# Decode and prompt step of a hybrid attention layer: loading order and small copies of the sample group's softmax

## The chip, the cores and the metric

One Trainium2 chip, all 8 cores. Each core runs the same program on its own part of the work, and no core waits for another. The metric is the device time in microseconds (us) of the slowest core. A profile is one execution; its span runs from the first to the last instruction of a core, and the page is that of the slowest core.

## The reference

One layer of a decoder, for a prompt of 1024 tokens and for 8 sample sequences of 4 new tokens each (model width 1024, heads of 64). Mixer A has 8 heads of forgetting attention (4 key/value heads), where a cumulative log-forget term is added to the logits. Mixer B has 8 heads of dilated window attention. Both read one projection of the normed input, and both go into one output projection. For the sample group the keys and values are in caches: A's in pages (4096 past positions), B's in a window buffer of 2048.

```python
# A, new tokens over the paged past and themselves
s = concat([q . k_past, q . k_new]) * ATTN_SCALE + c_query - c_key      # masked
p = softmax(s)
o = p[..., :past] @ v_past + p[..., past:] @ v_new
# B, new tokens over [window buffer ; new rows], three (window, dilation) branches
k_cat = concat([cache_win_k, bk]); v_cat = concat([cache_win_v, bv])
o = merge_branches([dilated_branch_sample(bq, k_cat, v_cat, w, d, ...) for (w, d) in branches])
# then
x = x + rmsnorm(concat([o_a, o_b]) @ w_out) * g      # output projection
# gated ConvFFN: w_up (1024 x 5632), causal width-3 convolution, gelu(a) * b, w_down (2816 x 1024)
# a gated per-layer embedding: sigmoid(rmsnorm(x) @ w_gate) * (p @ w_ple)
```

## The kernel before, in words

Each core takes 128 prompt rows (plus a halo of 2) and one sample sequence of 4 tokens. All of the order is written by hand: every engine has its own list of instructions, and semaphores hold the lists together. There is no planner; a wait in a list holds up everything behind it in that list.

The stages, in time: loading x and splitting it for the precise products (to about 36 us); the input projection, TensorE without a gap (to 179); the prompt's attention, in head pairs that are scored, biased, normalised, turned (transposed) and weighed (to about 225); the sample's attention (about 214 to 250); the output projection with `w_out` (to 264); `w_up`, convolution, `w_down` (to 390); the gate and the end (to 413).

In the sample's attention the scores of A's past come in 8 groups of 512 positions. `turn_keys(g)` (L798; its transposes are L808) transposes a group's keys in two halves into PSUM, ScalarE copies the first half (`copy_keys`, L1158) and VectorE the second (L1532), and `score_past(g)` (L814; L825, L828) multiplies them with the queries. In the list of TensorE stand `turn_keys(3)`, `score_past(2)`, then `score_window()` (L842; L850, L852), which scores B's window keys `kw_t`, and then `turn_keys(4)`, `score_past(3)`, `turn_keys(5)`, and so on to `score_past(7)`. B's softmax runs between these on VectorE and ScalarE: bias and row maximum, `row_max(1)` (L1592: four copies, one reduction and four scalings that bring the maximum over four partition groups together), the exponential, and `factor(1)` (L1192), which needs `row_max(1)`. B's probabilities meet the window's values `v_w` in L912 (four column groups of the PE array, side by side; the window has seven tiles) and the four new value rows `v_b[:4, NT - 1]` in L914. VectorE scales the result (`out_b`, L1660), TensorE brings the heads back (L928), and VectorE copies each head's 4 columns into `mix` (L1672). For A, the exponentials are turned (L921, L924) and multiplied with the past values `v_c` (L942), scaled (L1677), brought back (L1002) and copied into `mix` by ScalarE (L1224). `out_half(m, mixer)` (L982) is the output projection for half of the mixed rows; the halves of B for m = 0 and 1 stand around L1002, those of A after the wait for `mixed_a`. L961 is a whole weight tile.

Three queues load. SP issues, in this order: `v_win` (L436, 1792 KB, into `v_w`), once 12 of the 16 score units have been biased; `k_win` (L451, 1792 KB, into `kw_t`); 8 tiles of `w_out` (L444, 512 KB each); after the heads are mixed `w_ple` and the tiles of `w_up`, each into the slot of a used tile. GpSimd gathers the past by page table (L534): the log-forget values, keys in four chunks and values in four chunks of 1 MB each. The last key chunk is issued when `turn_keys(1)` is through, the last value chunk when `turn_keys(5)` is through; `turn_keys(6)` needs the former and L942 the latter (`v_loaded` 64). The small loads at the start and the constants are not touched.

Of the kernel before, what the change touches and what calls it, by code (L numbers as in the profile page):

```python
# [22 lines left out]
DEC_SEQ = 4  # L23
PAGE = 128
HEAD = 64
HEADS = 8
# [11 lines left out]
OWN = SEQ // CORES  # L38
HALO = 2
TOK = SEQ + DEC_SEQ  # L40
OWN0 = SEQ - OWN - HALO
T = HALO + OWN + DEC_SEQ
NT = SEQ // P + 1
# [12 lines left out]
WIN_TILES = 7  # L56
# [43 lines left out]
def build(nc, d):  # L100
# [3 lines left out]
    def sem(name):  # L104
        if name not in sems:
            sems[name] = nc.alloc_semaphore(name)
        return sems[name]
# [224 lines left out]
    with nc.Block() as block:  # L332
        @block.sync
        def _(sp):
# [97 lines left out]
                sp.dma_start(to[:], d[name]).then_inc(sem("tail_loaded"), 16)  # L432
            for u in range(TABLES, TABLE_LOADS):
                load_bias(u)
            sp.wait_ge(sem("biased"), UNITS - 4)
            sp.dma_start(v_w[:, :, :], d["v_win"]).then_inc(sem("v_win_loaded"), 16)  # L436

            def load_tile(i):
                kind, at, kn = tiles[i]
# [9 lines left out]
            sp.wait_ge(sem("keys_stored"), 16 * 2)  # L449
            sp.wait_ge(sem("small_built"), 7)  # L450
            sp.dma_start(kw_t[:, :, :], d["k_win"]).then_inc(sem("k_win_loaded"), 16)  # L451
            sp.wait_ge(sem("biased"), UNITS)
            for i in range(8):
                load_tile(i)
            sp.wait_ge(sem("mixed_a"), HEADS)
            sp.wait_ge(sem("mixed_b"), HEADS)
            sp.dma_start(w_ple[:, :, :], d["w_ple"]).then_inc(sem("ple_loaded"), 16)
            for i in range(8, len(tiles)):
                load_tile(i)
# [9 lines left out]
        def _(pool):  # L469
            nc.gpsimd.memset(q_halo[:, :], 0.0).then_inc(sem("halo_cleared"), 1)  # L470
            nc.gpsimd.memset(forget_halo[:, :], 0.0).then_inc(sem("halo_cleared"), 1)
            nc.gpsimd.memset(mean_of[:, :], 1.0 / D_MODEL)
            pool.wait_ge(sem("gains_loaded"), 16)
            for k in range(KT):
                pool.wait_ge(sem(input_loaded(k)[0]), input_loaded(k)[1])
# [117 lines left out]
            gather_values(3)  # L593


            pool.wait_ge(sem("mixed_a"), HEADS)
            pool.wait_ge(sem("mixed_b"), HEADS)
            pool.wait_ge(sem("tail_loaded"), 64)
            nc.gpsimd.tensor_copy(up[:, :, HALO + OWN:HALO + OWN + 2], state[:, :, :]).then_inc(sem("state_put"), 1)
            pool.wait_ge(sem("up_read"), UT)  # L600
# [4 lines left out]
        def _(pe):  # L605
# [302 lines left out]
            pe.wait_ge(sem("out_read"), PAIRS)  # L908
            for t in range(2):
                for c in range(4):  # L910
                    if 2 * c + t < WIN_TILES:
                        nc.tensor.matmul(pp[groups[c], 6, :], probs_b[:, t, groups[c]], v_w[:, 2 * c + t, :], start=(t == 0),  # L912
                                         stop=(t == 1))
            nc.tensor.matmul(pp[groups[3], 6, :], probs_b[:DEC_SEQ, 1, groups[3]], v_b[:DEC_SEQ, NT - 1, :],  # L914
                             start=False, stop=True).then_inc(sem("b_weighed"), 1)

            for i in range(2):
                pe.wait_ge(sem("a_exped"), i + 1)
# [76 lines left out]
                    .then_inc(sem("summed"), 1)  # L995


            pe.wait_ge(sem("mixed_b"), HEADS)
            out_half(0, 1)
            pe.wait_ge(sem("a_out"), 1)  # L1000
            for a in range(2):
# [1 line left out]
                                        start=True, stop=True)  # L1003
            last.then_inc(sem("a_back"), 1)
            out_half(1, 1)
            pe.wait_ge(sem("mixed_a"), HEADS)
            for m in range(KT):
                if m >= 3:
                    pe.wait_ge(sem("y_read"), m - 2)
# [47 lines left out]
        def _(act):  # L1057
# [134 lines left out]
            def factor(x):  # L1192

                act.wait_ge(sem(f"row_max{x}"), 4)
                nc.scalar.activation(soft[:, x, FACTOR:FACTOR + 1], soft[:, x, OWN_MAX:OWN_MAX + 1], ACT.Exp,
                                     bias=soft[:, x, MINUS_ALL:MINUS_ALL + 1]).then_inc(sem(f"factor{x}"), 1)
# [4 lines left out]
            for g in range(3, SLOTS // 4):  # L1201
                copy_keys(g)
                if g == 4:
                    act.wait_ge(sem("b_shift"), 1)
                    nc.scalar.activation(logits_b, logits_b, ACT.Exp, bias=soft[:, 1, MINUS_MAX:MINUS_MAX + 1],
                                         accum_out=soft[:, 1, DENOM:DENOM + 1]).then_inc(sem("b_exped"), 1)
                    factor(1)

            act.wait_ge(sem("a_shift"), 1)
# [8 lines left out]
            act.wait_ge(sem("a_turned"), 1)  # L1218
            nc.scalar.copy(probs_a[:, 0:4, :], pp[:, 0, :].rearrange("p (s q) -> p s q", q=P)).then_inc(sem("a_probs_act"), 1)
            act.wait_ge(sem("a_back"), 1)  # L1220
            for u in range(HEADS):
                r0 = u % 2 * HEAD
                c0 = u // 4 * 32 + u * DEC_SEQ
                nc.scalar.copy(mix[r0:r0 + HEAD, u // 2, HALO + OWN:T], pp[r0:r0 + HEAD, 2, c0:c0 + DEC_SEQ])\  # L1224
                    .then_inc(sem("mixed_a"), 1)


            def read_sub_layer(base, q, row):
# [55 lines left out]
        def _(dve):  # L1284
# [35 lines left out]
            def sample_values(c, to):  # L1320

                n = job_at[("V", c, NT - 1)]
                dve.wait_ge(sem("projected"), n + 1)
                nc.vector.tensor_copy(to, pp[0:DEC_SEQ, bank_of(n), 0:V_COLS[c]]).then_inc(sem("sample_added"), 1)
                dve.wait_ge(sem("sample_added"), 2 * c if c else 1)
                nc.vector.tensor_tensor(to, pp[32:PACK, bank_of(n), 0:V_COLS[c]], to, ALU.add).then_inc(sem("dve_evac"), 1)

            def sample_scaled(c):

                to = v_b[:DEC_SEQ, NT - 1, (c - 1) * V_COLS[c]:c * V_COLS[c]]  # L1330
                sample_values(c, to)
                wait_evacuated(dve, job_at[("V", c, NT - 1)])
                nc.vector.tensor_scalar(to, to, rstd[:DEC_SEQ, NT - 1:NT], None, ALU.mult).then_inc(sem("sample_added"), 1)
# [258 lines left out]
            def row_max(x):  # L1592

                dve.wait_ge(sem(f"soft_step{x}"), 1)
                for c in range(4):
                    last = nc.vector.tensor_copy(by_group[:, x, c:c + 1], soft[c * 32:(c + 1) * 32, x, OWN_MAX:OWN_MAX + 1])
                last.then_inc(sem(f"soft_step{x}"), 1)
                dve.wait_ge(sem(f"soft_step{x}"), 2)
                nc.vector.tensor_reduce(by_group[:, x, 4:5], by_group[:, x, 0:4], AX.X, ALU.max).then_inc(sem(f"soft_step{x}"), 1)
                dve.wait_ge(sem(f"soft_step{x}"), 3)  # L1600
                for c in range(4):
                    nc.vector.tensor_scalar(soft[c * 32:(c + 1) * 32, x, MINUS_ALL:MINUS_ALL + 1], by_group[:, x, 4:5], -1.0,
                                            None, ALU.mult).then_inc(sem(f"row_max{x}"), 1)
# [30 lines left out]
            nc.vector.tensor_scalar(soft[:, 1, MINUS_MAX:MINUS_MAX + 1], soft[:, 1, OWN_MAX:OWN_MAX + 1], -1.0, None,  # L1634
                                    ALU.mult).then_inc(sem("b_shift"), 1)
            copy_keys(4)
            row_max(1)
            for g in range(4, SLOTS // 4):
                if g + 1 < SLOTS // 4:
                    copy_keys(g + 1)  # L1640
                if g == SLOTS // 8:
                    dve.wait_ge(sem("past_scored"), SLOTS // 8)
                    nc.vector.tensor_reduce(group_max[:, 0:1], pp[:, 0, :], AX.X, ALU.max).then_inc(sem("a_step"), 1)
                if g == B_TURN:
                    weigh_denom(1)
                    dve.wait_ge(sem("b_turned"), 1)
                    nc.vector.tensor_copy(probs_b[:, :, :], pp[:, 5, 0:2 * P].rearrange("p (s q) -> p s q", q=P))\
                        .then_inc(sem("b_probs"), 1)
# [17 lines left out]
            dve.wait_ge(sem("a_step"), 6)  # L1666
            weigh_denom(0)
            dve.wait_ge(sem("b_back"), 1)
            for u in range(HEADS):
                r0 = u % 2 * HEAD  # L1670
                c0 = u // 2 * 32 + u * DEC_SEQ
                nc.vector.tensor_copy(mix[r0:r0 + HEAD, 4 + u // 2, HALO + OWN:T], pp[r0:r0 + HEAD, 4, c0:c0 + DEC_SEQ])\  # L1672
                    .then_inc(sem("mixed_b"), 1)
            scale(0, pp[:, 7, 2 * P:2 * P + 1])
            dve.wait_ge(sem("soft_step0"), 5)
            dve.wait_ge(sem("a_weighed"), 1)
# [252 lines left out]
```

## Time and profile before

| what | value |
|---|---|
| median of 3 runs (lowest, highest) | 417.81 us (416.4, 418.31) |
| the profiled execution, span of its slowest core (4) | 413.1 us |
| spans of the eight cores | 409.1 to 413.1 us |
| TensorE busy | 395.8 us (96%) |
| VectorE, ScalarE, GpSimd busy | 181.0, 138.1, 47.0 us |
| chain that ended last, by engine | PE 80%, DMA 11%, DVE 5% |
| DMA | 84.99 MB, mean 206 GB/s |

How to read it: PE is the matmul side of TensorE, PEld its weight loads, DVE is VectorE, ACT ScalarE, POOL GpSimd, SPq and POOLq the queues from which SP and GpSimd issue transfers. A busy time is a sum over the whole span, so the 96% say little about one stage; the idle time that stands before an instruction, and what ended it, says what it waited for. The time of the profiled execution is told on the page by its span; the runs' times are longer by what lies before the first and after the last instruction.

### The profile page before, as it was taken

The page shows a single profiled execution, that of the slowest core. Times are in us where ns is not written, and L with a number is a line of the kernel's source. Part 1 is how long each engine was busy: PE and PEld are TensorE (multiplying, and loading weights), DVE is VectorE, ACT ScalarE, POOL GpSimd, SP SyncE. Part 2 cuts the span into 40 slices and gives each one's busy share as a digit, 9 for nine tenths or more (in the row PEclk, how much of TensorE's full clock was granted, in tenths as well). Part 3 has the DMA queues.
Part 4 walks back from the last instruction along what each step waited for, and adds up shares of the span by engine and source line. Part 5 has one row for each costly group of instructions (what it writes and reads, how often), then busy time and mean ns, then how long its engine had stood idle before and what let it go on. Part 6 is the DMA issues. An engine that isn't in the chain of part 4 may idle for free.

```text
span 413.1 us, 8767 instructions; the slowest of 8 cores (409.1 to 413.1 us)
## 1 busy us (share of the span) xinstructions
PE 395.8 (96%) x3615; PEld 374.2 (91%) x3615; DVE 181.0 (44%) x563; ACT 138.1 (33%) x326; POOL 47.0 (11%) x85
## 2 busy tenths in 40 slices
PE   7799999999999999998998899899999999999986
PEld 7798999999999999776787658899999999999986
DVE  2574043033541111667882651376656556100174
ACT  3552776140030000355653324354333333211161
POOL 2330072030010002045211000000000000000000
PEclk9899999999999999998999999999999999999999
DMA  6957930415251239439999934999889888888501
GB/s 162 284 174 215 304 108 21 122 51 194 77 153 44 96 65 258 137 108 279 304 340 326 338 131 131 303 346 378 298 268 302 285 281 259 266 295 284 192 0 55
DMA packets 29175, 84.99 MB, mean 206 GB/s; under 512 B 3988, under 2 KB 11352, under 8 KB 27728
## 3 DMA queue, kind: packets, MB, share of 16 engines
q1 hardware_dynamic: 27408, 75.08, 56.8%
q0 software_dynamic: 1584, 9.34, 7.4%
q8 instruction: 29, 0.48, 0.5%
q14 instruction: 10, 0.08, 0.1%
q10 hardware_dynamic: 144, 0.02, 0.0%
HBM read 82.93 MB, written 1.49 MB: 204 GB/s over the span
## 4 chain that ended last, share of the span: by engine, by line
PE 80%; DMA 11%; DVE 5%; ACT 1%; issue 1%; SPq 1%; ACTq 0%; DVEq 0%
PE pp L961 34%; PE pp L609 27%; DMA x_in<-in_x_t 5%; DMA kw_t<-in_k_win 4%; PE pp L660 4%; PE pp L972 2%; PE pp L724 2%; PE pp L634 1%; DMA keep<-in_keep 1%; PE pp L779 1%; PE pp L942 1%; PE pp L753 1%; PE pp L982 1%; DMA w_raw<-in_w_kv 1%; DVE probs L1485 1%
## 5 line engine op out<-in xcount | busy, mean ns | idle before, releaser
L609 PE MATMUL pp<-w_hi,x_hi 128*128 128x256 f32 (+1 forms) x184 | 52.6, 286 | 2.4 <-DVE x_lo L1288 2.4
L609 PE MATMUL pp<-w_hi,x_lo 128*128 128x256 f32 (+1 forms) x184 | 52.6, 286 | 0.0
L609 PE MATMUL pp<-w_lo,x_hi 128*128 128x256 f32 (+1 forms) x184 | 52.5, 285 | 0.0
L609 PE MATMUL pp<-x_hi,w_hi 128*128 128x344 f32 (+1 forms) x144 | 46.6, 324 | 0.0
L609 PE MATMUL pp<-x_hi,w_lo 128*128 128x344 f32 (+1 forms) x144 | 46.0, 319 | 0.0
L609 PE MATMUL pp<-x_lo,w_hi 128*128 128x344 f32 (+1 forms) x144 | 45.9, 319 | 0.0
L961 PE MATMUL pp<-xg,table 128*128 128x134 f32 x368 | 43.5, 277 | 0.0
L961 PEld LDWEIGHTS pp<-xg,table 128*128 128x128 f32 x368 | 42.8, 189 | 0.0
L1269 ACT ACTIVATE conv<-up,taps 128x134 f32<-128x134 f32 x44 | 21.7, 498 | 49.3 <-DVE up L1721 49.3
L609 PEld LDWEIGHTS pp<-w_hi,x_hi 128*128 128x128 f32 x184 | 35.5, 193 | 2.7 <-DVE x_lo L1288 2.6
L1132 ACT ACTIVATE probs<-probs,neg_max 128x1024 f32<-128x1024 f32 (+1 forms) x16 | 15.0, 937 | 63.3 <-DVE neg_max L1475 63.3
L609 PEld LDWEIGHTS pp<-w_hi,x_lo 128*128 128x128 f32 x184 | 35.3, 192 | 0.0
L609 PEld LDWEIGHTS pp<-w_lo,x_hi 128*128 128x128 f32 x184 | 35.3, 192 | 0.0
L961 PE MATMUL pp<-xg,tw_l 128*128 128x134 f32 x288 | 34.0, 277 | 0.0
L961 PEld LDWEIGHTS pp<-xg,tw_l 128*128 128x128 f32 x288 | 33.4, 189 | 0.0
L1727 DVE SCALAR_TENSOR_TENSOR conv<-up,taps,conv 128x134 f32<-128x134 f32 x88 | 31.1, 354 | 2.7 <-ACT conv L1269 1.2
L1409 DVE TENSOR_TENSOR kp<-pp,rstd_bc 128x344 f32<-128x344 f32 (+1 forms) x18 | 9.3, 514 | 48.3 <-PE pp L609 48.3
L609 PEld LDWEIGHTS pp<-x_hi,w_hi 128*128 128x128 f32 x144 | 27.0, 188 | 0.8 <-issue 0.7
L609 PEld LDWEIGHTS pp<-x_lo,w_hi 128*128 128x128 f32 x144 | 27.1, 188 | 0.1
L609 PEld LDWEIGHTS pp<-x_hi,w_lo 128*128 128x128 f32 x144 | 27.1, 188 | 0.0
L1720 DVE TENSOR_TENSOR up<-pp,rs 128x130 f32<-128x130 f32 x44 | 12.9, 293 | 26.2 <-PE pp L961 26.1
L1069 ACT ACTIVATE w_hi<-w_raw 128x512 fp32r<-128x512 f32 (+1 forms) x24 | 13.9, 623 | 28.9 <-PE pp L609 25.6
(277 smaller groups left out, 674.8 us busy)
## 6 DMA issues: line engine op xcount, KB each, us to landing
table<-in_w_up SPq DMA_DIRECT2D x22, 512.0 KB, 6.3
tw_l<-in_w_up SPq DMA_DIRECT2D x16, 512.0 KB, 6.5
w_raw<-in_w_kv SPq DMA_DIRECT2D x20, 256.0 KB, 6.0
x_in<-in_x_rows SPq DMA_DIRECT2D x8, 512.0 KB, 9.7
table<-forget_rows SPq DMA_DIRECT2D x8, 512.0 KB, 11.1
table<-in_w_down SPq DMA_DIRECT2D x8, 512.0 KB, 4.6
x_in<-in_x_t SPq DMA_DIRECT2D x7, 514.0 KB, 7.7
table<-in_w_out SPq DMA_DIRECT2D x6, 512.0 KB, 22.0
```

The source lines that it names most:

```text
L609: ins = nc.tensor.matmul(out, a[p], b[q], start=first and part == 0, stop=last and part == 2)
L634: last = nc.tensor.matmul(pp[:PACK, bank, 0:V_COLS[m]], x_sample[:, k, :], w[m % 2][:, k, 0:V_COLS[m]], start=(k == 0 and w is w_hi), stop ...
L660: last = nc.tensor.matmul(pp[:, bank, 0:T], w_q_of(m)[:, k * P:(k + 1) * P], x_own[:, k, :], start=(k == 0), stop=(k == KT - 1))
L724: last = nc.tensor.matmul(pp[:, 2 * s + j // 2, j % 2 * 2 * P:(j % 2 + 1) * 2 * P], qp[half(s), m, HALO:HALO + OWN], kp[half(s), i, j * 2 ...
L961: last = nc.tensor.matmul(out, slot_of(i)[:, k, :], moving[:, k, :], start=(first and k == 0), stop=(last_part and k == kn - 1))
L972: ins = nc.tensor.matmul(pp[:, n - i, 0:T], slot_of(n)[:, k, :], xg[:, k, :], start=(k == 0), stop=(k == KT - 1))
L1069: nc.scalar.activation(w_hi[c % 2][:, 2 * i:2 * i + 2, 0:w], w_raw[:, n % 4, :, 0:w], ACT.Copy)\
L1132: nc.scalar.activation(row, row, ACT.Exp, bias=neg_max[:, u % 4:u % 4 + 1], scale=-1.0, accum_out=denom[:, u % 4:u % 4 + 1]).then_inc(sem( ...
L1269: nc.scalar.activation(conv[:, j % 6, :], up[:, j, 2:UW], ACT.Identity, scale=taps[:, 2, j:j + 1], bias=taps[:, 3, j:j + 1]).then_inc(sem( ...
L1409: nc.vector.tensor_tensor(kp[:, m, c0:c1], pp[:, bank_of(n), 0:c1 - c0], rstd_bc[:, c0:c1], ALU.mult)\
L1720: nc.vector.tensor_tensor(up[:, j, 0:HALO + OWN], bank[:, 0:HALO + OWN], rs[:, 1, 0:HALO + OWN], ALU.mult)
L1727: nc.vector.scalar_tensor_tensor(out=conv[:, j % 6, :], in0=up[:, j, tap:tap + T], scalar=taps[:, tap, j:j + 1], in1=conv[:, j % 6, :], op ...
```

## The change

On SP's queue `v_win` moves from before `k_win` to behind it, and both `v_win` and the `w_out` tiles now wait until `k_win` has landed. On VectorE `row_max(1)` moves from before to after the next `copy_keys`, and `factor(1)` on ScalarE one group on likewise. The new value rows are read as a full tile of 128 rows, which GpSimd clears at the start; the separate product of L914 goes, and the eighth place of the loop is taken by that tile. The eight copies of 4 columns each on ScalarE, and the eight on VectorE, become two copies each with strides, one for each half of the partitions; the counts of `mixed_a` and `mixed_b` that others wait for go from 8 to 2.

```diff
-            sp.wait_ge(sem("biased"), UNITS - 4)
-            sp.dma_start(v_w[:, :, :], d["v_win"]).then_inc(sem("v_win_loaded"), 16)
...
             sp.dma_start(kw_t[:, :, :], d["k_win"]).then_inc(sem("k_win_loaded"), 16)
+            sp.wait_ge(sem("k_win_loaded"), 16)
             sp.wait_ge(sem("biased"), UNITS)
+            sp.dma_start(v_w[:, :, :], d["v_win"]).then_inc(sem("v_win_loaded"), 16)
             for i in range(8):
                 load_tile(i)
-            sp.wait_ge(sem("mixed_a"), HEADS)
-            sp.wait_ge(sem("mixed_b"), HEADS)
+            sp.wait_ge(sem("mixed_a"), 2)
+            sp.wait_ge(sem("mixed_b"), 2)
...
+            nc.gpsimd.memset(v_b[:, NT - 1, :], 0.0).then_inc(sem("halo_cleared"), 1)
...
             for t in range(2):
                 for c in range(4):
-                    if 2 * c + t < WIN_TILES:
-                        nc.tensor.matmul(pp[groups[c], 6, :], probs_b[:, t, groups[c]], v_w[:, 2 * c + t, :], start=(t == 0),
-                                         stop=(t == 1))
-            nc.tensor.matmul(pp[groups[3], 6, :], probs_b[:DEC_SEQ, 1, groups[3]], v_b[:DEC_SEQ, NT - 1, :],
-                             start=False, stop=True).then_inc(sem("b_weighed"), 1)
+                    rows = v_w[:, 2 * c + t, :] if 2 * c + t < WIN_TILES else v_b[:, NT - 1, :]
+                    last = nc.tensor.matmul(pp[groups[c], 6, :], probs_b[:, t, groups[c]], rows, start=(t == 0), stop=(t == 1))
+            last.then_inc(sem("b_weighed"), 1)
...
                     nc.scalar.activation(logits_b, logits_b, ACT.Exp, bias=soft[:, 1, MINUS_MAX:MINUS_MAX + 1],
                                          accum_out=soft[:, 1, DENOM:DENOM + 1]).then_inc(sem("b_exped"), 1)
+                if g == 5:
                     factor(1)
...
-            for u in range(HEADS):
-                r0 = u % 2 * HEAD
-                c0 = u // 4 * 32 + u * DEC_SEQ
-                nc.scalar.copy(mix[r0:r0 + HEAD, u // 2, HALO + OWN:T], pp[r0:r0 + HEAD, 2, c0:c0 + DEC_SEQ])\
-                    .then_inc(sem("mixed_a"), 1)
+            for s in range(2):
+                blocks = pp[half(s), 2, 4 * s:4 * s + 96].rearrange("p (a c) -> p a c", c=48)[:, :, 0:16]
+                nc.scalar.copy(mix[half(s), 0:4, HALO + OWN:T].rearrange("p (a b) t -> p a b t", b=2),
+                               blocks.rearrange("p a (b e) -> p a b e", e=8)[:, :, :, 0:DEC_SEQ]).then_inc(sem("mixed_a"), 1)
...
                 to = v_b[:DEC_SEQ, NT - 1, (c - 1) * V_COLS[c]:c * V_COLS[c]]
+                dve.wait_ge(sem("halo_cleared"), 3)
...
             copy_keys(4)
-            row_max(1)
             for g in range(4, SLOTS // 4):
                 if g + 1 < SLOTS // 4:
                     copy_keys(g + 1)
                 if g == SLOTS // 8:
+                    row_max(1)
...
-            for u in range(HEADS):
-                r0 = u % 2 * HEAD
-                c0 = u // 2 * 32 + u * DEC_SEQ
-                nc.vector.tensor_copy(mix[r0:r0 + HEAD, 4 + u // 2, HALO + OWN:T], pp[r0:r0 + HEAD, 4, c0:c0 + DEC_SEQ])\
-                    .then_inc(sem("mixed_b"), 1)
+            for s in range(2):
+                blocks = pp[half(s), 4, 4 * s:4 * s + 160].rearrange("p (m c) -> p m c", c=40)
+                nc.vector.tensor_copy(mix[half(s), 4:, HALO + OWN:T], blocks[:, :, 0:DEC_SEQ]).then_inc(sem("mixed_b"), 1)
```

## Rows read from the trace of the kernel before

**Rows 1.** The cores' spans and mean granted TensorE clock.

```profile
core 2: 411.5 us, clock 0.996
core 3: 412.9 us, clock 0.996
core 4: 413.1 us, clock 0.992
```

**Rows 2.** The chain of waits, core 4: start us, us, what.

```profile
211.08 15.66 DMA kw_t<-in_k_win
```

**Rows 3.** Timeline of TensorE, core 4: start us, us, work [idle before <-releaser].

```profile
187.98 3.40 PE L724 MATMUL pp<-kp,qp 64*128 64x256 f32 x16 [1.36 <-DVE neg_max L1475]
...
226.79 1.50 PE L850 MATMUL pp<-kw_t,q_s_b 128*32 128x256 f32 x26 [1.19 <-DMA kw_t<-in_k_win]
...
233.72 1.06 PE L808 MATMUL pp<-ident,k_c 128*128 128x128 f32 x8 [0.84 <-ACT probs L1158]
...
238.79 1.92 PE L912 MATMUL pp<-v_w,probs_b 128*32 128x512 f32 x14
240.64 1.04 PE L914 MATMUL pp<-v_b,probs_b 4*32 4x512 f32 x2
...
243.76 1.93 PE L942 MATMUL pp<-v_c,probs_a 128*32 128x256 f32 x32
...
251.41 2.10 PE L982 MATMUL pp<-mix,table 128*128 128x134 f32 x16 [0.52 <-ACT mix L1224]
```

**Rows 4.** DMA issues, core 4: count, KB each, median us to landing.

```profile
v_w<-in_v_win SPq DMA_DIRECT2D x1, 1792.0 KB, 13.7
kw_t<-in_k_win SPq DMA_DIRECT2D x1, 1792.0 KB, 15.7
```

**Rows 5.** Stretches of core 4: engines' busy times; last three: clock, DMA share, GB/s.

```profile
220.00:222.00 2.00, 2.00 (x44) 1.79 (x44) 0.24 (x1) 1.02 (x4) 0.00 (x0) 1.00 0.97 343
240.00:242.00 2.00, 2.00 (x12) 0.52 (x7) 1.36 (x10) 1.68 (x7) 0.00 (x0) 1.00 0.43 176
```

**Rows 6.** Timeline of GpSimd, core 4: last key gather, last value gather.

```profile
218.97 1.02 POOL L534 DMA_INDIRECT k_c<-in_pool_k,row_ids  x1 [1.74 <-PE pp L808]
...
232.88 1.00 POOL L534 DMA_INDIRECT v_c<-in_pool_v,row_ids  x1 [12.89 <-PE pp L808]
```

**Rows 7.** Tile k_c, core 4, 218 to 220 us: the last key gather.

```profile
DMA to landing us min/median/max: 11.3/11.3/11.3
```

**Rows 8.** Tile v_c, core 1, 225 to 240 us: the last value gather.

```profile
DMA to landing us min/median/max: 10.0/10.0/10.0
```

**Rows 9.** Tile v_c, core 7, 225 to 240 us: the last value gather.

```profile
DMA to landing us min/median/max: 11.0/11.0/11.0
```

**Rows 10.** DMA queues, core 7, 241 to 242 us: packets, MB, share.

```profile
q1 hardware_dynamic: 95, 0.34, 83.2%
```

**Rows 11.** Timeline of TensorE, core 5.

```profile
239.68 1.93 PE L942 MATMUL pp<-v_c,probs_a 128*32 128x256 f32 x32 [0.15 <-DMA v_c<-in_pool_v,row_ids]
```

**Rows 12.** Timelines of TensorE and GpSimd, core 3.

```profile
226.60 1.50 PE L850 MATMUL pp<-kw_t,q_s_b 128*32 128x256 f32 x26 [0.78 <-DMA kw_t<-in_k_win]
243.57 1.93 PE L942 MATMUL pp<-v_c,probs_a 128*32 128x256 f32 x32
232.69 1.00 POOL L534 DMA_INDIRECT v_c<-in_pool_v,row_ids  x1 [12.44 <-PE pp L808]
```

**Rows 13.** Timelines of ScalarE and VectorE, core 4.

```profile
232.80 0.29 ACT L1195 ACTIVATE soft<-soft 128x1 f32<-128x1 f32 x1 [1.52 <-DVE soft L1602]
249.93 1.42 ACT L1224 COPY mix<-pp 64x4 f32<-64x4 f32 x8 [7.04 <-PE pp L1002]
241.79 0.75 DVE L1660 TENSOR_SCALAR out_b<-pp,soft 128x512 f32<-128x512 f32 x1 [0.44 <-PE pp L914]
```

**Rows 14.** Stretches of core 4, TensorE: busy (count), granted clock, DMA share, GB/s.

```profile
188.00:192.00 4.00, 4.00 (x24) 0.57 1.01 308
225.00:229.00 4.00, 2.81 (x67) 1.00 0.93 306
```

More of the change, by code:

```diff
@@ L593, in _ @@
             gather_values(3)
-            pool.wait_ge(sem("mixed_a"), HEADS)
-            pool.wait_ge(sem("mixed_b"), HEADS)
+            pool.wait_ge(sem("mixed_a"), 2)
+            pool.wait_ge(sem("mixed_b"), 2)
             pool.wait_ge(sem("tail_loaded"), 64)
@@ L995, in mean_squares @@
                     .then_inc(sem("summed"), 1)
-            pe.wait_ge(sem("mixed_b"), HEADS)
+            pe.wait_ge(sem("mixed_b"), 2)
             out_half(0, 1)
@@ L1005, in _ @@
             out_half(1, 1)
-            pe.wait_ge(sem("mixed_a"), HEADS)
+            pe.wait_ge(sem("mixed_a"), 2)
             for m in range(KT):
```

## The prediction

> **What bounds the kernel now.** I read the cores first: the run is as long as its slowest core, and core 4 (413.1 us) and core 3 (412.9) lead, with core 2 a step below them [rows 1]. The profiled execution's own time is that span of 413.1; the median of the three runs, 417.81, is 4.7 above it, and I leave those 4.7 as they are. Then the chain of waits. It gives 15.66 us to the landing of `kw_t` [rows 2], which looks like the prize of this change. The timeline of TensorE takes most of it back: while that transfer was in flight TensorE had other work (weighing, key turns), and it stood idle before `score_window` for 1.19 us only [rows 3]. So the chain says who was last, and the idle time says what is to be had. The same timeline shows every other thing the change can touch, in order: 0.84 idle before the key turn at 233.72, the small matmul of line 914 at 240.64, and 0.52 idle before line 982 at 251.41 [rows 3]. After that TensorE has no gap that a DMA makes, so what is saved by 251 us is saved at the end.
>
> **k_win first, v_win and w_out behind it.** Before, `v_win` stands on SP's queue ahead of `k_win`; they take 13.7 and 15.7 us, 1792 KB each [rows 4], while the DMA engines run at 343 GB/s [rows 5]. TensorE is free for the window keys at 226.79 - 1.19 = 225.6, that is 14.5 us after the issue at 211.08 [rows 2, 3]. Without `v_win` in front, 1.8 MB at 343 GB/s is 5.4 us; an estimate with start and completion is 9, bounds 5.4 and 15.7. I take 9 (landing near 220, against 225.6): the 1.19 goes. Behind the new wait on SP stand `v_win`, eight w_out tiles (4.2 MB), `w_ple` and the up tiles. `v_win` issued at 220 lands at 234 by its own 13.7; its reader starts at 238.79 [rows 3], at 236.6 if all the savings below came. The w_out tiles then flow until about (1.8 + 4.2 + two gathers of 1.05 MB) / 343 GB/s = 24 us after 222, so 246; the first is wanted past 246 and lands more than ten earlier, the last is read as the eighth. Neither is late. If k_win stays at 15.7, `v_win` is late, which is a rival below.
>
> **What is late next.** The past keys and values come by gathers from GpSimd's queue, gated by key turns: the last key gather starts at 218.97, the last value gather at 232.88 [rows 6]. The value gather (all of its 1 MB) must be in before line 942, at 243.76 [rows 3]. It is nearly late now: it took 10.0 us on core 1 and 11.0 on core 7 [rows 8, 9], and on core 5 TensorE already waits for it, 0.15 us [rows 11]. The longer ones are those that share the engines to the end: on core 7, SP's queue (q1) still moved 0.34 MB in a microsecond near its end [rows 10]; the key gather, in full traffic, took 11.3 [rows 7], while on core 4 the traffic had fallen to a 0.43 share by 240 [rows 5]. The change puts 1.8 MB of `v_win` ahead of w_out in that time, so w_out runs to 246 and the value gather never gets the engines alone: I take 11.1 on each core, bounds 10.0 and 11.7 (an estimate, 0.4 over the key gather).
>
> The Trainium skill (DMA: Bandwidth & Descriptors, "Issuing engines are not separate DMA queues") says that transfers of SP, ScalarE and GpSimd run on the same 16 engines and interleave, so a wait put on SP's queue moves a collision and removes none. The spread from 10.0 to 11.0 agrees [rows 8, 9]; by this rule the sum stays the one below, and with separate queues it would be the first rival's.
>
> The value gather is issued when the fifth key turn is through. That turn follows the window scores, so its issue moves by exactly the `kw_t` wait that goes, and by nothing of the later savings. Core 4: 232.88 - 1.19 + 11.1 = 242.79, against 243.76: line 942 starts 0.97 earlier. Core 3 waited 0.78 and issues at 232.7: 232.7 - 0.78 + 11.1 = 243.02 against 243.57, 0.55 earlier [rows 12]. A core without the wait moves nothing here or loses some tenths.
>
> **Small copies behind one more key copy.** `row_max(1)` on VectorE (nine small operations) holds up ScalarE's `factor(1)`, which waits 1.52 for it, and behind that on ScalarE the key copy for which TensorE waits 0.84 [rows 3, 13]. With both moved one group on, that copy runs at once. Those 1.5 us then stand before the next VectorE key copy instead: placing the operations in order with their present durations, the next turn is held about 0.2, so 0.84 - 0.2 = 0.64 is saved at the end of the key scores. The last key gather, if `v_win` slows it by up to 2 us (230.3 to 232.3), eats part of that. Both happen before line 942 and lie under the value gather.
>
> **New value rows as a full tile.** The pair of line 914 (1.04 us of TensorE) goes; its product becomes the fourth column group of a round in which three run side by side, which I price at 0 (bounds 0 and 0.6, one matmul's length; four side by side are what the first round shows by 14 matmuls in 1.92) [rows 3]. VectorE's `out_b` waits only 0.44 for line 914 and is then bound by its own small copies [rows 13], so 0.44 is what is felt. It too lies before line 942. The memset of the tile is one GpSimd operation more at the start, under an idle stretch that waits for x; the wait for it on VectorE comes some 80 us later. Both 0; if the cover were gone, some tenths on a queue that is not on the path.
>
> **Strided head copies.** The eight ScalarE copies take 1.42 us [rows 13], two of 64 x 16 elements about 0.4 (bounds 0.3 and 1.4; the present ones of 64 x 4 take 0.18 each, and four times the elements is still few). TensorE has `out_half(1, 1)` to do meanwhile, so of the 1.0 saved only its idle time counts: 0.52, on every core [rows 3]. It comes after line 942 and is the part that nothing hides. The VectorE copies end 3 us before their reader: 0. SP's `w_ple` and up tiles are released earlier by at least as much as TensorE, so they are no later than now.
>
> **The sum.** Core 4: 0.97 + 0.52 = 1.49, to 411.6. Core 3: 0.55 + 0.52 = 1.07, to 411.8. Core 2, which has no `kw_t` wait, stays below with anything from 0 up. The slowest is then 411.8, 1.3 less: 417.81 - 1.3 = 416.5 us. With 10.0 for the value gather core 3 gains 2.2, to 410.7 (415.4 us); with 11.7 it gains 0.5, to 412.4 (417.1 us).
>
> **Rivals.**
> *The value gather is not late* (chance 0.2). Then all the savings add: on core 4, 1.19 + 0.64 + 0.44 + 0.52 = 2.8; on core 3, 0.78 in place of 1.19 makes 2.4, to 410.5. 413.1 - 410.5 = 2.6: 415.2 us. It needs the gather to take at most 9.8 us on core 4 (from 231.69 to 241.5); the 10.0 of core 1 is close to that, the 11.0 of core 7 against it [rows 8, 9]. The Trainium skill (same page, "Anatomy of one DMA — SWDGE (gpsimd) path") has a fit of 2.0 us plus bytes over 436 GB/s, by which 1.05 MB would be in after 4.4 us and this rival would be sure; the 10.0 to 11.3 of the rows show that it doesn't hold with the engines shared.
> *The clock falls in the new wait* (0.1, the slower side). The wait for the gather would be 242.79 - 241.5 = 1.3 us. An idle stretch of 1.36 before 187.98 [rows 3], with other short ones ahead, was followed by four microseconds of a granted clock of 0.57, mostly the 1.2 GHz level: 4 x 0.43 = 1.7 us lost [rows 14]. Against it: with the 1.19 idle at 225.6 the clock stayed at 1.00 [rows 14]. It decides where the new gap has the effect of the one before 187.98 and not of the one at 225.6; core 3 then ends at 411.8 + 1.7 = 413.5, 0.4 later than the slowest now: 418.2 us.
> *k_win does not land sooner* (0.05). At its 15.7 it lands at 226.75 and `v_win` is issued then; sharing with the value gather it takes k_win's 15.7 too, to 242.5 against its reader at 238.79. Of these 3.7 us line 914 gives back 1.04 and line 982 0.52: 2.1 slower, 419.9 us. The point is a landing of k_win after 223, with 13.7 us more to the reader. Against it: the 5.4 us that 343 GB/s would need.
>
> **How the numbers follow.** My case has 0.6; the remaining 0.05 is for what I don't see. What a measurement of this kernel can tell from no change is about 0.5%, 2.1 us; the three runs alone span 1.9. The forecast of 1.3 lies inside it and passes it in one case in six; the first rival passes it in three of four: faster 0.25. Slower takes a part of the two slow rivals and the rest: 0.06. Same 0.69. The range takes 415.2 with half a microsecond below, and 418.2 on the other side: 414.7 to 418.3.
>
> **What would show it.** `kw_t` lands some 9 us after its issue, with no TensorE idle before line 850; the turn at 233.72 follows without a gap; line 914 is gone; a new idle time of 1 us or more before line 942, released by `v_c`; none before line 982. The prediction is wrong if line 942 starts with no wait for `v_c` (then faster), or if TensorE waits for `v_w` or a w_out tile, or if the granted clock falls near 243.

## The result and the profile after

The changed kernel takes 420.8 us (median of 16 runs, 418.28 to 424.33), the kernel before 417.73 beside it (16 runs): ratio 1.007, 95% interval 1.0048 to 1.0091. It is 0.7% slower, some 2.9 us; 416.5 was predicted, with 414.7 to 418.3 as range. (Comparisons leave out runs in which the cores of a die ran at a lower clock throughout, as all did on the chip that gave the 443 to 447 us below; where too few were left, no ratio is given.)

The cores first, answering [rows 1]: span and mean granted TensorE clock in the profiled execution. Before, the leading cores ended at 413.1.

```profile
core 1: 417.6 us, clock 0.979
core 3: 418.1 us, clock 0.975
core 4: 413.2 us, clock 0.996
core 6: 411.9 us, clock 0.996
```

Longer span goes with lower clock. As a trend that holds over the 16 runs taken core by core: cores with a mean clock of 0.994 or more have a mean span of 411.35 us, those of 0.970 to 0.982 one of 417.7. It isn't the whole of a core's span: core 5, not shown, took 417.5 at 0.988, and TensorE stood idle on it twice for 1.70 us (up to 221.3 and up to 229.6) where the profile shows nothing that it waited for. Such stretches come in every kernel, before the change too (0.6 us in the mean of the cores between 200 and 242, 0.8 after), and blur a comparison of single cores.

Then the chain of waits of core 3 (start us, us, what), where `kw_t` stood before [rows 2]:

```profile
220.28 12.53 DMA k_c<-in_pool_k,row_ids
232.81 12.27 DMA v_c<-in_pool_v,row_ids
245.12 3.64 PE pp L941 x32
250.27 3.57 PE pp L941 x32
```

`kw_t` is gone from the chain and the last two gathers stand in its place; behind them the 32 matmuls of line 941 (line 942 before) appear at nearly twice the 1.93 us that they took in [rows 3].

TensorE's timeline of core 3 (start us, busy us, line, operation, tiles, count, [idle before <- what ended it]), from the key turn on:

```profile
233.53 1.09 PE L809 MATMUL pp<-ident,k_c 128*128 128x128 f32 x8 [0.72 <-DMA k_c<-in_pool_k,row_ids]
...
238.64 1.49 PE L913 MATMUL pp<-v_w,probs_b 128*32 128x512 f32 x11
239.54 0.59 PE L913 MATMUL pp<-v_b,probs_b 128*32 128x512 f32 x1
...
242.04 1.08 PE L927 MATMUL pp<-same_row,out_b 128*128 128x32 f32 x8 [0.20 <-DVE out_b L1660]
245.12 3.64 PE L941 MATMUL pp<-v_c,probs_a 128*32 128x256 f32 x32 [2.01 <-DMA v_c<-in_pool_v,row_ids]
...
250.20 3.64 PE L941 MATMUL pp<-v_c,probs_a 128*32 128x256 f32 x32
...
254.99 0.53 PE L1001 MATMUL pp<-same_row,out_a 128*128 128x32 f32 x4
255.35 3.00 PE L981 MATMUL pp<-mix,table 128*128 128x134 f32 x24
```

The value rows' extra matmul pair is gone and the output projection runs on behind line 1001 without a gap: those edits did what they say. Ahead of line 941 stands a wait of 2.01 us for the last value gather. The same line on core 6:

```profile
242.84 1.93 PE L941 MATMUL pp<-v_c,probs_a 128*32 128x256 f32 x32 [1.43 <-DMA v_c<-in_pool_v,row_ids]
```

Same matmuls, same kind of wait, but 1.93 us. The difference is the clock. The stretches of core 3 (us, PE busy with count; then the other engines, granted clock, DMA share, GB/s), whole lines:

```profile
216.00:220.00 4.00, 4.00 (x62) 3.62 (x64) 2.27 (x9) 2.25 (x11) 0.44 (x3) 1.00 0.74 309
220.00:224.00 4.00, 4.00 (x92) 3.39 (x87) 1.57 (x4) 1.09 (x5) 1.02 (x1) 1.00 0.24 42
...
240.00:244.00 4.00, 2.91 (x25) 1.88 (x17) 3.01 (x15) 2.00 (x8) 0.00 (x0) 0.99 0.94 292
244.00:248.00 4.00, 2.88 (x28) 1.39 (x32) 0.00 (x0) 0.00 (x0) 0.00 (x0) 0.50 0.93 378
248.00:252.00 4.00, 4.00 (x32) 1.56 (x28) 0.33 (x2) 0.00 (x0) 0.00 (x0) 0.50 0.05 19
252.00:256.00 4.00, 4.00 (x37) 2.73 (x30) 0.48 (x1) 0.41 (x3) 0.03 (x1) 0.73 0.00 0
```

Two things are to be seen. From 244 the granted clock is 0.50, the 1.2 GHz level, for about ten microseconds. And at 220 to 224 the DMA engines move 42 GB/s where 343 had been typical [rows 5]: SP sits in its new wait for `k_win` with everything else behind it (`k_win` lands at 221.13 on this core, and `v_win` is issued only then). That is (343 - 42) x 4 us = 1.2 MB not moved, 3.5 us at 343 GB/s, and the traffic that shares the engines with the value gather ends near 248, where the prediction had 246.

What SP's queue (q1) moved on core 3 while the last value gather was under way (packets, MB, share), before (232.69 to 242.81) and after (232.81 to 245.08):

```profile
q1 hardware_dynamic: 607, 2.18, 62.5%
```

```profile
q1 hardware_dynamic: 808, 2.96, 67.0%
```

In the mean of the cores it is 2.0 MB before and 2.7 after, and the gather takes 10.3 us before and 12.0 after: 0.7 MB at 343 GB/s is 2.0 us, about the 1.7 that it grew by.

All cores, from TensorE's timelines (wait before line 941, then the time of its two groups of 32 matmuls; 1.93 is full clock, about 3.6 half):

| core | 0 | 1 | 2 | 3 | 4 | 5 | 6 | 7 |
|---|---|---|---|---|---|---|---|---|
| wait for `v_c`, us | 2.03 | 3.13 | 2.39 | 2.01 | 1.66 | 2.53 | 1.43 | 2.04 |
| first group, us | 2.51 | 3.64 | 3.22 | 3.64 | 3.50 | 3.38 | 1.93 | 3.64 |
| second group, us | 3.64 | 3.64 | 1.93 | 3.64 | 1.93 | 1.93 | 1.93 | 3.64 |

The mean wait is 2.15 us. The clock lost, as 24 us x (1 - mean clock of 236 to 260), is 1.7 to 5.0 us on seven cores, nothing on core 6, 2.9 in the mean. The stretch from the end of line 927 (928 before) to the start of line 1001 (1002 before) took 5.5 to 5.8 us on every core before (mean 5.59) and takes 7.0 to 13.0 now (mean 10.32): 4.7 us more, 2.15 of it the wait and the rest the clock (a little less than the 2.9, as part of the half clock falls into the wait). The mean span of the cores grew by 3.3 (411.3 to 414.6), so the change saves 1.4 around this place.

### The profile page after: what moved, and what is told of

It is laid out like the page before. It is cut to its first block, busy times and chain, and to the rows that moved or that the text cites. A ratio compares the mean times of both kernels' runs of the same rounds, so it can differ in the third digit from the quotient of the medians.

```text
span 418.1 us, 8759 instructions; the slowest of 8 cores (411.9 to 418.1 us)
## 1 busy us (share of the span) xinstructions
PE 400.5 (96%) x3615; PEld 377.3 (90%) x3615; DVE 179.8 (43%) x557; ACT 137.0 (33%) x320; POOL 47.7 (11%) x86
## 4 chain that ended last, share of the span: by engine, by line
PE 83%; DMA 9%; DVE 4%; issue 2%; ACT 1%; DVEq 0%; ACTq 0%; POOLq 0%
PE pp L960 33%; PE pp L610 32%; PE pp L661 4%; DMA k_c<-in_pool_k,row_ids 3%; DMA v_c<-in_pool_v,row_ids 3%; DMA x_in<-in_x_t 3%; PE pp L971 2%; PE pp L725 2%; PE pp L941 2%; PE pp L635 1%; PE pp L754 1%; PE pp L981 1%; PE pp L780 1%; DVE probs L1475 1%; DVE probs L1485 1%
## 5 line engine op out<-in xcount | busy, mean ns | idle before, releaser
L1718 DVE TENSOR_TENSOR up<-pp,rs 128x130 f32<-128x130 f32 x44 | 12.9, 294 | 26.1 <-PE pp L960 26.0
## 6 DMA issues: line engine op xcount, KB each, us to landing
table<-forget_rows SPq DMA_DIRECT2D x8, 512.0 KB, 11.8
```

The costliest lines, as they stand in the source:

```text
L1718: nc.vector.tensor_tensor(up[:, j, 0:HALO + OWN], bank[:, 0:HALO + OWN], rs[:, 1, 0:HALO + OWN], ALU.mult)
```

## The experiments

The theory to test (C): the order of SP's loads makes the last value gather longer, TensorE waits for it, and behind the wait the clock falls. The rivals: the wait alone costs what is lost and the clock is a by-product (W); the other edits, not the order, bring TensorE to a gather that is no later than before (O); any late gather does it, whatever made it late (G). Four of the kernels ran first on another chip: 446.47 us with the filler, 447.34 the order alone, 444.27 without the order, 443.0 with the early gather, against 445.47 for the kernel before. These gave no ratios and are not argued from; their expectations stand ahead of those of the repeats.

**TensorE kept busy through the wait.** The changed kernel with matmuls of constants, whose product nobody reads, ahead of line 941's wait; 16 of them first:

```
             last.then_inc(sem("b_back"), 1)
+            for _ in range(16):
+                nc.tensor.matmul(pp[:, 5, 0:P], ones[:, :], ones[:, :], start=True, stop=True)
             pe.wait_ge(sem("v_loaded"), 64)
```

> The changed kernel with 16 full 128x128 matmuls into a free PSUM bank put ahead of the wait for the last value gather; their product is read by nobody. Theory C (the clock): what the change loses is the granted clock that falls in that wait and stays at 1.2 GHz through line 941 and on; with TensorE fed for about 2.2 us of the 1.4 to 3.1 us wait the clock stays at 1.00, both groups of line 941 take 1.93 us on nearly every core, the slowest core ends 3 to 4 us earlier than in the changed kernel, 416.5 to 418. Theory W (the wait): the late landing of the gather alone makes the loss and the clock is a bystander; the filler then changes nothing or adds what it outlasts the wait by, 420.5 to 421.5.

> The changed kernel with 16 full 128x128 matmuls into a free PSUM bank put ahead of the wait for the last value gather; their product is read by nobody. Theory C (the clock): what the change loses is the granted clock that falls in that wait and stays at 1.2 GHz through line 941 and on; with TensorE fed for about 2.2 us of the 1.4 to 3.1 us wait the clock stays at 1.00, both groups of line 941 take 1.93 us on nearly every core, the slowest core ends 3 to 4 us earlier than in the changed kernel, 416.5 to 418. Theory W (the wait): the late landing of the gather alone makes the loss and the clock is a bystander; the filler then changes nothing or adds what it outlasts the wait by, 420.5 to 421.5.

> The changed kernel with the 16 filler matmuls ahead of the wait for the last value gather. Theory C: 0.5 to 0.8% below the changed kernel on the same chip (0.998 to 1.003 of the kernel before), though the gather lands no sooner. Theory W: level with the changed kernel or above it.

> The changed kernel beside the one with the filler, on one chip. Theory C: 1.004 to 1.010 of the kernel before, both groups of line 941 lengthened on most cores.

Measured: ratio 1.0007 (0.9978 to 1.0037); repeated on another chip as h1_filler 1.0025 (0.9993 to 1.0057), where the unmodified change, h0_changed, had 1.0046 (1.0019 to 1.0073). The 0.2% between the two is less than the 0.5 to 0.8 that was expected, and the intervals overlap. The clock behind the filler was 1.00 on all cores of both runs (it fell once ahead of it, on core 3 of the first run, at a wait of 2.17 us for `k_c`). TensorE's timeline of core 6 in the repeat (the 16 matmuls are two each in the trace):

```profile
244.28 3.82 PE L931 MATMUL pp<-ones 128*128 128x128 f32 x32
248.03 1.93 PE L943 MATMUL pp<-v_c,probs_a 128*32 128x256 f32 x32
```

Line 943 (941 in the change) takes 1.93 and there is no wait; the stretch is 9.19 us on every core, against 10.32 in the change. But the filler outlasts the landing by 0.8 to 1.7 us (3.2 and 4.4 on the two cores that had waited for `k_c`), so it charges more for the wait than the wait did. So a shorter one, nine matmuls:

> The changed kernel with 9 filler matmuls (about 2.0 us by the 3.58 us that 16 took) ahead of the wait for the last value gather, so that they end with or before its landing on most cores, where 16 outlasted it by 0.8 to 1.7 us. Theory C: the clock stays at 1.00 on nearly all cores and the stretch from the end of the heads' way back to line 1001 falls from a mean of 10 us to about 8, that is the 5.6 of before and the wait of 2.3: 1.000 to 1.003 of the kernel before, 0.3 to 0.5% under the changed kernel. If only unbroken work up to the landing holds the clock, it falls on half the cores and the gain is half.

Measured: 1.0000 (0.9974 to 1.0026). TensorE's timeline of core 6:

```profile
242.84 2.25 PE L931 MATMUL pp<-ones 128*128 128x128 f32 x18
245.89 1.93 PE L943 MATMUL pp<-v_c,probs_a 128*32 128x256 f32 x32 [0.80 <-DMA v_c<-in_pool_v,row_ids]
```

The gather is as late as in the change (11.7 to 13.0 us, with up to 1.09 us of wait left behind the filler), TensorE is held up at least as long, but mostly with work, and line 943 takes 1.93 us on all cores. The stretch is 8.2 us in their mean, against 10.3 in the change and 5.6 before. So of the 4.7 us that this place lost, 2.1 go with the clock alone, and 2.6 are the wait, which this kernel still pays. Rival W falls: the wait without the fall costs about what the change saves elsewhere, and what is left as a loss of the whole run comes and goes with the clock. (The unmodified change didn't run beside this one; its 1.007 and 1.0046 are of other chips, and the interval of the latter overlaps a little.)

**The order and the other edits apart.** The change with SP's old order, and the kernel before with SP's new order alone. The order's core:

```
-            sp.wait_ge(sem("biased"), UNITS - 4)
-            sp.dma_start(v_w[:, :, :], d["v_win"]).then_inc(sem("v_win_loaded"), 16)
...
             sp.dma_start(kw_t[:, :, :], d["k_win"]).then_inc(sem("k_win_loaded"), 16)
+            sp.wait_ge(sem("k_win_loaded"), 16)
             sp.wait_ge(sem("biased"), UNITS)
+            sp.dma_start(v_w[:, :, :], d["v_win"]).then_inc(sem("v_win_loaded"), 16)
```

> The changed kernel with the loading order of before (v_win ahead of k_win, nothing waits for k_win's landing); the small copies, the full tile and the strided copies stay. Theory C: TensorE reaches the value products 1 to 2 us earlier than before, the gather lands where it did (10 to 11 us after its issue), so a wait of 0.5 to 1.5 us, and the clock falls on fewer cores than in the changed kernel: 417 to 419. If the order is the whole cause, no wait or a short one and no fall: 416 to 417.

> The changed kernel with the loading order of before (v_win ahead of k_win, nothing waits for k_win's landing); the small copies, the full tile and the strided copies stay. Theory C: TensorE reaches the value products 1 to 2 us earlier than before, the gather lands where it did (10 to 11 us after its issue), so a wait of 0.5 to 1.5 us, and the clock falls on fewer cores than in the changed kernel: 416.5 to 418.5. If the order is the whole cause, no wait or a short one and no fall: 416 to 417.

> The kernel before with only the loading order changed (v_win and the first w_out tiles behind k_win's landing). Theory C: line 942 is reached about 1 us earlier only on the cores that waited for k_win, the value gather takes 11 to 13 us in place of 10 to 11, so a wait of 0.5 to 2 us stands before it and the clock falls on some cores: 418 to 420. If the loss were made by the copies and the full tile alone, this stays at 417 to 418 with no fall of the clock near 243.

> The kernel before with only the loading order changed (v_win and the first w_out tiles behind k_win's landing). Theory C: the value gather takes 11 to 13 us in place of 10 to 11 and line 942 is reached at most 1 us earlier, so a wait of 0.5 to 2 us and a fall of the clock on some cores: 1.002 to 1.006 of the kernel before. Rival O (the order costs nothing by itself, only the shortened path meets the gather): no wait over 0.5 us, 0.998 to 1.001.

> The kernel before with only the loading order changed. Theory C: waits of 0.7 to 2.3 us for the value gather, the clock down where the wait is 1 us or more: 1.001 to 1.005 of the kernel before. Rival O (the order costs nothing by itself): 0.997 to 1.000.

Measured: without the order 0.998 (0.9944 to 1.0016); the order alone 1.0076 (1.0037 to 1.0115), more than any theory had written down. With the order alone all cores wait before line 942 (0.66 to 2.21 us) and the clock falls on six. The tile `v_c` on core 2 of the order alone, and TensorE there:

```profile
DMA to landing us min/median/max: 13.1/13.1/13.1
```

```profile
244.85 2.96 PE L942 MATMUL pp<-v_c,probs_a 128*32 128x256 f32 x32 [2.21 <-DMA v_c<-in_pool_v,row_ids]
...
249.25 3.48 PE L942 MATMUL pp<-v_c,probs_a 128*32 128x256 f32 x32
```

The last gather takes 11.8 to 13.1 us there, 9.3 to 11.6 with the old order, though in that kernel the other edits do bring TensorE nearer to it: six cores wait 0.49 to 1.85 us, and the clock fell on four. Rival O falls as the cause of the loss: the order makes it, the other edits have a small part in it. Which half of the order does it, the wait on SP or `v_win`'s place behind it, was not tried. g2_order_only gave a profile and no ratio: gathers of 11.7 to 13.2 us on the cores 4 to 7, the clock fallen on 4 and 6, which waited 2.27 and 1.70, and not on 5 and 7, which waited 0.82 and 0.99.

**A late gather made in another way.** The kernel before, with the last value gather issued one key turn (two halves) later:

```
-            pool.wait_ge(sem("k_turned"), 12)
+            pool.wait_ge(sem("k_turned"), 14)
```

> The kernel before, and only its last value gather issued one key turn later (after the seventh half of the eight, some 2.6 us later). It makes the wait before line 942 without any other part of the change: about 2.3 us. Theory C: the clock falls behind it on most cores and the whole is 2.3 plus 2 to 5 us, 421 to 424. Theory W: 2.3 us, 420.

Measured: 1.0035 (1.0006 to 1.0065), and the waits expected didn't come: 0 to 0.73 us. The later gather is a faster one. The tile `v_c` of core 1:

```profile
DMA to landing us min/median/max: 7.5/7.5/7.5
```

It took 6.9 to 8.9 us on the cores, where it took 10.0 and 11.0 before [rows 8, 9]: by then most of SP's traffic is through, and 0.7 to 1.6 MB of it moved beside the gather (1.5 to 2.7 before). So this gather's length follows what else is under way, and a delay of its issue comes back mostly in its length. The run therefore doesn't test G, and no other run does. The stretch is 5.95 us in the mean, 0.4 above the kernel before. The rest of its 0.35% stays open; its one profile has more of the idle stretches that wait for nothing shown (2.3 us in the mean of the cores between 200 and 242, against 0.6). One row of core 1 is unlike the others:

```profile
244.57 1.08 PE L928 MATMUL pp<-same_row,out_b 128*128 128x32 f32 x8
245.58 3.44 PE L942 MATMUL pp<-v_c,probs_a 128*32 128x256 f32 x32
```

Here the first group runs at half clock with no wait before it at all.

**The cause taken away.** The last gather in a buffer of its own, so that it needn't wait until the key turns have emptied the old one; issued near 224, when the weighing is over, seven to nine microseconds earlier:

```
+    v_last = sb(sample, "v_last", [P, CHUNK_SLOTS, KV_W])
...
-            pool.wait_ge(sem("k_turned"), 12)
+            pool.wait_ge(sem("weighed"), PAIRS)
             gather_values(3)
...
+                                            v_c[:, 4 * g + c, :] if g < 6 else v_last[:, 4 * g + c - 24, :],
```

> The changed kernel with the last value gather in a buffer of its own (in the space of the prompt's turned probabilities), so that it is issued when the last prompt pair is weighed, near 224, not after the fifth key turn, near 232. Both theories: no wait before line 941, no fall of the clock, all the savings of the change come through: 414.5 to 416. If it is slower than the kernel before, something else in the change costs time, for instance w_out or v_win landing late.

> The changed kernel with the last value gather in a buffer of its own (in the space of the prompt's turned probabilities), so that it is issued when the last prompt pair is weighed, near 224, not after the fifth key turn, near 232. Both theories: no wait before line 941, no fall of the clock, all the savings of the change come through: 414.5 to 416. If it is slower than the kernel before, something else in the change costs time, for instance w_out or v_win landing late.

> The changed kernel with the last value gather in its own buffer. Theory C: 0.994 to 0.997 of the kernel before, no wait before the value products and the clock at 1.00 there.

Measured: ratio 0.9955 (0.9926 to 0.9984); again on another chip, as h4_v3_early, 0.994 (0.991 to 0.9971). No core waits for `v_last`, and the clock is 1.00 there on all. Core 3 of the repeat, with its span:

```profile
core 3: 413.9 us, clock 0.992
```

```profile
245.13 1.93 PE L942 MATMUL pp<-v_c,probs_a 128*32 128x256 f32 x32
...
247.85 1.07 PE L942 MATMUL pp<-v_c,probs_a 128*32 128x256 f32 x16
248.74 1.05 PE L942 MATMUL pp<-v_last,probs_a 128*32 128x256 f32 x16
249.72 1.19 PE L983 MATMUL pp<-mix,table 128*128 128x134 f32 x8
250.74 0.53 PE L1003 MATMUL pp<-same_row,out_a 128*128 128x32 f32 x4
```

From the end of line 928 at 245.20 to line 1003 at 250.74 the stretch is 5.54 us, the 5.59 of the kernel before. This kernel beats both others: what the change saves elsewhere comes through, 1.9 to 2.5 us by the ratios, near the 2.6 that the first rival's sum had given.

Whether that gain is the early gather's own is told by the kernel before with the early gather alone, and what the order adds by the change with the early gather and the old order:

> The kernel before, and only the last value gather in its own buffer, issued near 224. It was hardly waited for before (0 to 0.15 us), so theory C expects no change: 0.998 to 1.001. If the early gather is itself the gain, and not that it lets the shorter path through, it reaches 0.9955 here too.

> The changed kernel with the loading order of before and the last value gather in its own buffer, issued near 224. No wait before the value products in either theory. Theory C: it differs from the version with the new order (0.9955) only by the k_win wait of 0 to 1.8 us that some cores keep: 0.995 to 0.999. If the new order helps by more than that wait, this is slower than 0.999; if it harms (the last key gather slowed by v_win), this is under 0.995.

> As the last, with the loading order of before. If the new order is worth only the k_win wait of some cores: 0.995 to 0.999, at or just above the version with the new order. If the order slows the last key gather by more than it saves: below it.

Measured: the early gather alone 1.0006 (0.995 to 1.0062), no gain to be seen, though by few runs; with the other edits and the old order 0.9958 (0.9937 to 0.9979), against 0.994 with the new order, on the same chip. (g6_v3_early_no_order gave no ratio; in its profile TensorE waits 1.15 and 1.56 us for `kw_t` on cores 2 and 4.) So the gain is most likely that of the small edits (the two intervals overlap from 0.995 to 0.998). The order's own worth, the 0.8 to 1.2 us that it takes from the wait for `kw_t`, was not to be told from nothing (0.18%, the intervals overlap). The kernel before with the early gather shows the row without a cause once more, on its core 3:

```profile
243.07 1.08 PE L929 MATMUL pp<-same_row,out_b 128*128 128x32 f32 x8
244.08 3.47 PE L943 MATMUL pp<-v_c,probs_a 128*32 128x256 f32 x32
```

The change itself once more:

> The changed kernel itself, beside the others on one chip. Theory C: 1.4 to 3 us of wait for the value gather on each core, the granted clock at 0.5 behind it on most cores, 1.004 to 1.010 of the kernel before.

Its profile shows waits of 1.76 to 2.85 us before line 941 and the clock fallen behind them on all eight cores; it gave no ratio.

## Why the prediction was wrong

What held, step by step. `kw_t` landed after 8.3 to 10.6 us (9 forecast), and no core waits for it. `v_w` came in 9.7 to 12.4 us and neither it nor a w_out tile is late. The key turn no longer waits for ScalarE; as the prediction allowed for, a slower last key gather takes part of that back, but on core 3 alone (13.2 us and a wait of 0.72; 6.1 to 12.5 us and no wait on the others). The fourth column group costs nothing: line 913 does with four what line 912 did with three, and line 914's 1.04 us are gone. ScalarE's eight copies are two (about 0.4 forecast):

```profile
255.55 0.36 ACT L1223 COPY mix<-pp 64x16 f32<-64x16 f32 x2 [13.55 <-PE pp L1001]
```

The wait of 0.52 us in the output projection went with them. And the new wait is where the prediction put it, before line 941, for the value gather, on every core.

Two steps failed.

First, a term of the sum: the value gather was taken at 11.1 us with 11.7 as its upper bound, and measured 11.2 to 12.9. The new wait is 2.15 us in the mean and not 1.3, and the cores that had no wait for `kw_t`, for which the prediction allowed "some tenths", have it too (1.43 to 3.13 on cores 0, 1, 2, 5 and 6). The bound came from the key gather in full traffic, 11.3 [rows 7], on the thought that it can't get worse than that; the step overlooked what SP's new wait does to the queue itself. While SP waits for `k_win` the engines stand at a share of 0.24, and what they don't move then they move later, under the gather: 2.7 MB of SP's beside it in place of 2.0. The Trainium skill (DMA: Bandwidth & Descriptors, "Issuing engines are not separate DMA queues") says that transfers started by SP, ScalarE and GpSimd run on the same 16 DMA engines and interleave, which the prediction took as a reason that the sum stays. The trace agrees with the rule, by these 2.7 MB, and not with that use of it: the collision was not only moved, it grew. By this step alone 2.15 - 1.3 = 0.85 us of the forecast's 1.3 would go, and the kernel would still have stood within what can be told from no change.

Second, the step that decided the sign: the clock behind the wait was a rival with a chance of 0.1 and a price of 1.7 us. It fell on seven of eight cores, and cost 1.7 to 5.0 on these. The argument against it was one row: with 1.19 us idle at 225.6 the clock had stayed at 1.00 [rows 14]. That was another place and a shorter wait, and the place counts. Counted over the profiles of all kernels without a filler but the first four runs, 35 of 37 waits of 1.0 to 3.2 us before the value products were followed by the half clock within 4 us; of 58 idle stretches of 1.0 to 3.1 us between 200 us and the end of line 927, 9 were. Near 243 TensorE does groups of 32 columns and small products around the wait; that this is why is a guess that no run tested. The price was read from another place too: at 188 to 192 [rows 14] the half clock ended within four microseconds, and here it lasted about 10 us on three cores, 6.8 on one and 3.4 on three. The Trainium skill (TensorE: Matmul & The Clock Gate, "HAM oscillation — how this bites in real kernels") tells of a loop in which each wait for a DMA lets the clock fall and the work behind it starts at half rate. The trace agrees in kind: 7 of 8 cores, after waits of 1.66 to 3.13 us.

With both sizes right the prediction's path gives the result. Core 3, which sets the end, leaves line 927 at 243.11, 0.5 us earlier than before; from there to the end of line 1001 it takes 6.3 more, the wait of 2.01 and the clock; behind it 0.6 less. That is the 5.2 by which its span grew (412.9 to 418.1); over the runs 2.9 remain.

What stays open: what decides on which core the clock falls. Core 6 waited 1.43 us and kept it; with the old order core 1 waited 1.85 and kept it:

```profile
246.78 1.93 PE L941 MATMUL pp<-v_c,probs_a 128*32 128x256 f32 x32 [1.85 <-DMA v_c<-in_pool_v,row_ids]
```

These are the two of the 37. Of 14 waits of 0.1 to 1.0 us at this place one was followed by the fall, of 53 times without a wait three, in two kernels. Open as well: whether a gather made late in another way does the same (rival G), and which half of the order, the wait on SP or the place of `v_win`, makes it late.

## What to carry to other kernels

A wait that makes one load the only one in flight has two prices: the load that it favours comes sooner, and everything behind it on that queue is pushed into a later stretch, where it lengthens whatever shares the engines; look for the transfer that is nearly late there, and give it an earlier issue (a buffer of its own) in the same change. Price a new wait on TensorE by rows of the place where it will stand, not of a gap elsewhere: the half clock behind it can cost more than the wait (5.0 and 2.01 us on core 3). Matmuls of constants in the wait, no longer than it, tell the two apart.

## What was not expected of the hardware

The half clock lasted about 3.4, 6.8 or 10 us on different cores of one execution, though by the records TensorE was busy with groups of 32 columns from the end of the wait on (core 3, 248 to 252: busy 4.00 of 4 us, clock 0.50). It also came with no idle time before it, on one core of the later gather and two of the early gather alone (3.44, 3.47 and 3.48 us for what takes 1.93). And one gather of 1.05 MB took 6.9 to 8.9 us with 0.7 to 1.6 MB of SP's transfers beside it, 9.3 to 11.6 with 1.5 to 2.7, and 11.2 to 13.2 with 2.5 to 3.1.
